# The q products of a fused attention and FFN block with both parts of x side by side in one 512-column operand

## The edit

The q products take the high part and the rest of x as one moving operand of two times 256 columns. The two results by the high weight stay apart in the left and right half of a PSUM bank, and the matmul with the rest of the weight goes to the left half; a step has four matmuls in place of six. When a product is done, ScalarE copies the right halves to a new buffer UQ, and VectorE adds the left halves to them. The square, the high part and the rest of q are then made from UQ and no longer from PSUM. These two operations are a new piece, `q_in`, put at the same step as `q_out` 0 and ahead of it. The PSUM tile is given back after the addition, and the attention waits for the rest of q by a semaphore of its own.

```diff
@@ schedule
         nxt, late = (("k", g, 0) if g > 1 else ("q", g + 1, 0)), 7 if g == 2 else 0
+        P.put(nxt, late, "q_in", g, 0)
         P.put(nxt, late, "q_out", g, 0)
         P.put(nxt, 3 + late, "q_out", g, 1, 1)
         P.put(nxt, 4 + late, "q_out", g, 2)
@@ build
+    UQ = at("UQ", [128, 2, T], F32, 57)
@@ tensor, product
+            elif name == "q":
+
+                both = XHL[:, :, step.k, 0:T]
+                for j in range(2):
+                    pe.matmul(two(ps[:, j, :]), hi[:, 128 * j:128 * j + 128], both, start=step.first, stop=False,
+                              skip_group_check=True)
+                for j in range(2):
+                    end = pe.matmul(ps[:, j, 0:T], lo[:, 128 * j:128 * j + 128], xh, start=False, stop=step.last,
+                                    skip_group_check=True)
@@ tensor, attn phase 0
-                    w.wait_ge(*out_done("q", g))
+                    w.wait_ge(S["q_lo"], g + 1)
@@ scalar
+            elif job == "q_in":
+                g = key
+                w.wait_ge(*product_done("q", g))
+                if g:
+                    w.wait_ge(S["q_lo"], g)
+                ac.activation(UQ[:, :, :], result("q", g)[:, :, T:2 * T], ACT.Copy).then_inc(S["q_copied"], 1)
             elif (job, phase) == ("q_out", 0):
                 g, b = key, key % 2
                 if g >= 2:
                     w.wait_ge(*full(use("k_sum", g - 1, 0)))
-                w.wait_ge(*product_done("q", g))
-                ps = q_result(g).rearrange("p (a n) -> p a n", n=64)
+                w.wait_ge(*out_done("q", g))
+                ps = flat(UQ[:, :, :]).rearrange("p (a n) -> p a n", n=64)
@@ vector
+            elif job == "q_in":
+                g = key
+                w.wait_ge(S["q_copied"], g + 1)
+                dv.tensor_tensor(UQ[:, :, :], result("q", g)[:, :, 0:T], UQ[:, :, :], ALU.add).then_inc(out_sem("q", g), 1)
             elif (job, phase) == ("q_out", 1):
...
-                dv.scalar_tensor_tensor(out=rev(QL[b], 0, rows), in0=q_result(g).rearrange("p (a n) -> p a n", n=64),
+                dv.scalar_tensor_tensor(out=rev(QL[b], 0, rows), in0=flat(UQ[:, :, :]).rearrange("p (a n) -> p a n", n=64),
                                         scalar=gqk[:, 0:1], in1=rev(QH[b], 0, rows), op0=ALU.mult,
-                                        op1=ALU.subtract).then_inc(out_sem("q", g), 1)
+                                        op1=ALU.subtract).then_inc(S["q_lo"], 1)
```

More of the change, by code:

```diff
@@ L439 @@
         "qn_sq", "kn_sq", "q_tok", "k_tok", "l_max", "l_exp", "l_sum", "gated", "ha_hi", "ob_hi",
-        "mv_ones", "grow", "zeros", "y_part", "y", "y_hi", "xo")
+        "mv_ones", "grow", "zeros", "q_copied", "q_lo", "y_part", "y", "y_hi", "xo")
 def build(nc, I, out):
@@ L648, in result @@
         return PG[turn(name, g) % 2]
-    def q_result(g):
-        return result("q", g)[:, 0, :]
     def product_done(name, g):
```

## The program it belongs to

```python
def rms_norm(x, g):
    x32 = x.astype(jnp.float32)
    y = x32 * lax.rsqrt(jnp.mean(x32 * x32, axis=-1, keepdims=True) + EPS)
    return (y * g.astype(jnp.float32)).astype(x.dtype)

def project(t):                                  # t: 256 tokens x 2048, 16 heads of 128
    q, k, v = jnp.split(t @ w_qkv, 3, axis=-1)
    sh = (t.shape[0], t.shape[1], NA_HEADS, HEAD_DIM)
    return rms_norm(q.reshape(sh), q_g), rms_norm(k.reshape(sh), k_g), v.reshape(sh)

q, k, v = project(h)
qc, kc, vc = project(hc)
...
s_lat = jnp.einsum('bqhd,bkhd->bhqk', qb, kb).astype(jnp.float32) * scale + bias
```

## Where the time went without the edit

| | us |
|---|---|
| median of 3 executions | 2547.02 (2546.99 to 2547.84) |
| profiled execution, span from first to last instruction | 2544.7 (the three executions timed took 2546.99 to 2547.84) |
| TensorE matmul busy (PE) | 2512.1 (99%) |
| VectorE busy (DVE) | 1621.3 (64%) |
| ScalarE busy (ACT) | 1250.3 (49%) |
| GpSimd busy (POOL) | 144.6 (6%) |
| share of TensorE in the chain that ended last | 94% |
| mean DMA rate | 201 GB/s |

### Its profile

The page is one execution under the profiler, slowest core; times in us unless marked ns, Lnnn a source line. Parts: engine busy times, 40 slices in busy tenths (PEclk is TensorE's granted clock), DMA queues, the critical chain, the costliest instruction groups (busy, mean ns, idle before and its releaser), DMA issues.

```text
span 2544.7 us, 34507 instructions
## 1 busy us (share of the span) xinstructions
PE 2512.1 (99%) x13608; PEld 2130.9 (84%) x13608; DVE 1621.3 (64%) x2365; ACT 1250.3 (49%) x1897; POOL 144.6 (6%) x148
## 2 busy tenths in 40 slices
PE   6999999999999999999999999999999999999999
PEld 2688899998888888888888898988888888888887
DVE  3567787886588886566665666665555554545554
ACT  3244433334465554355554555555566665544443
POOL 1001100000001110001110000001000000000000
PEclk9999999999999999999999999999999999999999
DMA  9953777775569885566665465556554555555555
GB/s 335 340 182 113 239 244 241 244 248 183 208 192 274 265 257 195 193 189 189 191 189 190 163 178 174 174 166 186 172 163 150 160 169 186 182 190 186 187 189 165
DMA packets 459104, 511.42 MB, mean 201 GB/s; under 512 B 36771, under 2 KB 327682, under 8 KB 458432
## 3 DMA queue, kind: packets, MB, share of 16 engines
q1 hardware_dynamic: 455936, 501.11, 62.1%
q0 software_dynamic: 2864, 8.11, 1.1%
q10 hardware_dynamic: 144, 0.02, 0.0%
HBM read 506.93 MB, written 2.22 MB: 200 GB/s over the span
## 4 chain that ended last, share of the span: by engine, by line
PE 94%; ACT 2%; DVE 1%; SPq 1%; issue 1%; DMA 1%; DVEq 0%; ACTq 0%
PE PG L925 17%; PE PG L927 17%; PE PG L926 17%; PE PG L915 13%; PE PG L918 6%; PE PG L934 4%; PE PG L936 4%; PE PG L935 4%; PE PS L1039 1%; PE PS L830 1%; SPq L745 1%; PE PG L846 1%; PE PS L1103 1%; ACT wh L1178 1%; PE PG L848 1%
## 5 line engine op out<-in xcount | busy, mean ns | idle before, releaser
L1573 DVE TENSOR_TENSOR wl<-raw,wh 128x1024 fp32r<-128x1024 f32 (+1 forms) x745 | 911.2, 1227 | 699.2 <-ACT wh L1178 697.4
L1178 ACT ACTIVATE wh<-raw 128x1024 fp32r<-128x1024 f32 (+1 forms) x745 | 786.2, 1057 | 863.5 <-PE PG L927 575.6
L915 PE MATMUL PG<-FHL,wh 128*128 128x512 f32 x1376 | 430.7, 396 | 2.4 <-DVE UP L1829 1.5
L925 PE MATMUL PG<-wh,HHL 128*128 128x512 f32 x832 | 331.2, 398 | 0.1
L927 PE MATMUL PG<-wl,HHL 128*128 128x512 f32 x832 | 324.8, 390 | 0.0
L926 PE MATMUL PG<-wh,HHL 128*128 128x512 f32 x832 | 324.1, 390 | 0.0
L918 PEld LDWEIGHTS PG<-FHL,wl 128*128 128x128 f32 x1376 | 256.2, 188 | 59.6
L918 PE MATMUL PG<-FHL,wl 128*128 128x256 f32 x1376 | 267.9, 278 | 0.0
L915 PEld LDWEIGHTS PG<-FHL,wh 128*128 128x128 f32 x1376 | 210.8, 189 | 5.2 <-issue 3.7
L927 PEld LDWEIGHTS PG<-wl,HHL 128*128 128x128 f32 x832 | 156.2, 188 | 33.6
L926 PEld LDWEIGHTS PG<-wh,HHL 128*128 128x128 f32 x832 | 156.5, 188 | 30.6
(11 more groups left out here) (402 smaller groups left out, 4216.4 us busy)
## 6 DMA issues: line engine op xcount, KB each, us to landing
raw<-in_w_in SPq DMA_DIRECT2D x208, 512.0 KB, 3.4
raw<-in_w_up SPq DMA_DIRECT2D x344, 256.0 KB, 3.4
raw<-in_w_ada SPq DMA_DIRECT2D x128, 512.0 KB, 5.1
raw<-in_w_down SPq DMA_DIRECT2D x84, 512.0 KB, 4.0
raw<-in_w_qkv SPq DMA_DIRECT2D x80, 512.0 KB, 4.6
first<-in_w_ada SPq DMA_DIRECT2D x78, 256.0 KB, 6.8
raw<-in_w_o SPq DMA_DIRECT2D x32, 512.0 KB, 3.7
raw<-in_w_in SPq DMA_DIRECT2D x64, 256.0 KB, 3.0
```

What stands on the lines that cost most here:

```text
L915: pe.matmul(to, hi[:, 128 * j:128 * j + 128], flat(FHL[:, step.k, :, :]), start=step.first, stop=False, skip_group_check=True)
L925: pe.matmul(dst, xh[:, cols], hi, start=step.first and j % per == 0, stop=False, skip_group_check=True)
L1178: ac.activation(wh[n % NSPL][:, 0:src.shape[1]], src, ACT.Copy).then_inc(S["hi"], 1)
L1573: dv.tensor_tensor(wl[n % NSPL][:, 0:x], src, wh[n % NSPL][:, 0:x], ALU.subtract).then_inc(S["lo"], 1)
```

## Timing with the edit

The kernel now needs 1.3% more time.

The kernel takes 2580.53 us after the change (2579.8 to 2581.42) against 2547.2 us before: 33.3 us slower, a ratio of 1.0129 with a 95% interval of 1.0117 to 1.014.

A forecast was written before the change was run, and what follows sets the result against it. TensorE was taken to set the time from about 160 to 612 us, with VectorE close behind. 2547.0 - 2.6 + 20 = 2564.4 us, taken slightly lower as 2563 us, between 2553 and 2569.

The forecast's parts named there:

- The direction, and the place of the loss: Kernel slower, chance 0.90: TensorE stalls at q's sums of squares because VectorE's addition runs late; 20 us lost.
- Its waits of 4.5, 4.8, 4.3, 2.5 and 2.9 us: TensorE's forecast stalls for q's square in groups 3 to 7, in that order.
- The gaps of 1.1 and 1.5 us in groups 6 and 7: Before the change, the subtraction for QL came this long after TensorE's sums; stalls of 2.5 and 2.9 us were forecast.
- the sum 2547.0 - 2.6 + 20: Whole kernel: time before, less 2.6 us from shorter q steps, plus 20 us of TensorE stalls, giving 2564.4 us.
- As VectorE catches up during each stall, I take slightly less: VectorE's backlog shrinks while TensorE stalls, so the forecast was lowered from 2564.4 to 2563 us.
- What the form (four matmuls in a step and not six) saves: In q products, a step falls from 0.72 to 0.70 us; 128 steps save 2.6 us.
- Groups 0 and 1 with 1 us together: Stalls in the first two groups of the neighbourhood attention: perhaps 1 us lost together.
- Group 2 with nothing: No loss in group 2, since its pieces of q stand seven steps later.
- The rival: VectorE reaches the addition before the sums are due, leaving only shorter q steps: 2544.4 us; chance of faster 0.04.
- Which wait it was: In groups 3 to 7, TensorE, issuing in order, waits before q's sums for the square that follows the late addition.

## Review

### Why the prediction was right in its direction and wrong in its size

The main cause of the 33.3 us: the new addition stands in VectorE's queue behind the split of a weight tile and the sums of `w_ada`; ScalarE stands before the square of q until the addition is done; and TensorE waits for what ScalarE would have done by then, 19.6 us in five k products. These products lost 13.0 us more, and about 11.8 of them because the granted clock is at half behind each wait. Putting the copy and the addition (together called the join here) one step earlier, ahead of that weight tile, brought the time from 2580.5 to 2553.6 us; putting all pieces of q seven steps later brought it to 2548.8 us.

- The direction, and the place of the loss: right. The prediction said that the addition runs where the rest of q was made before, several us after the sums of the squares are due on TensorE. Its waits of 4.5, 4.8, 4.3, 2.5 and 2.9 us (19.0 us) came out as 5.33, 4.65, 4.42, 2.02 and 3.15 us (19.6 us). With six matmuls in a step again and the join kept, the kernel took 2581.2 us, so the loss comes with the join. The sum is closer than its parts: the first wait is 0.8 us longer than forecast, and there VectorE also stood 1.11 us for the weight tile's high part. The gaps of 1.1 and 1.5 us in groups 6 and 7, between the sums and the making of the rest of q, are 1.19 and 1.70 us in the trace of before; this changes the sum by 0.3 us.
- The step that failed: the sum 2547.0 - 2.6 + 20 counted a wait at its own length. It had no term for TensorE's clock behind a wait. The k products of groups 3 to 7 lost 32.6 us, 19.6 us by waits and 13.0 us behind them, in stretches at a granted clock of 0.5, that is 1.2 GHz and not 2.4. With the waits filled by matmuls whose results are thrown away, the clock stayed at 1.00 in all five, these products gave back 11.8 of the 13.0 us, and the kernel took 2569.5 us in place of 2580.5. This term is what put the time outside the range; with it the sum is 2564.4 + 13.0 = 2577.4 us. The 3 us that are left are 1.3 us before the first q product, 1.0 us in group 2, and small misses in the waits and in what the four-matmul form saves.
- The clock and the skill: the Trainium skill's page "TensorE: Matmul & The Clock Gate", section "HAM oscillation — how this bites in real kernels", says that waits put the clock gate back to half rate and that the price is half of the throttled time. This case's trace agrees. The waits of the section's example are of about 3 to 5 us; here half rate followed a wait of 2.02 us too. The clocks of the five k products (0.86, 0.90 and three times 0.95 of 31.8 to 36.0 us) stand for 27 us at half, so 13.5 us by this estimate, against 13.0 us measured, with some of the half-rate time inside the waits.
- "As VectorE catches up during each stall, I take slightly less": wrong. The first wait was the longest that was measured, and none was shorter than its forecast by more than 0.5 us.
- What the form (four matmuls in a step and not six) saves: 2.6 us were forecast. The rows shown ahead as a q product are of the v product of group 2; in the q product of group 3 the starts at 267.66, 267.78 and 267.90 us give the same 0.12 us, so the step of 0.72 us stands. The q products of groups 3 to 7 did get shorter by 1.9 us together. With the form alone, and q not put together from its halves, the kernel took 2546.2 us against 2547.7, within the noise (0.9985 to 1.0003); three k products got longer by 1.5 us. In the first of them TensorE waits 0.5 us for the square, whose time is set by ScalarE's weight tile and its transfer, and not by the end of the q product. The other two show no wait that names a reason.
- Groups 0 and 1 with 1 us together: right (0.9 us). Group 2 with nothing: wrong, it lost 1.0 us, mostly by a wait of 0.79 us for attention weights from VectorE.
- The rival, that VectorE would be there in time and the kernel get faster, to 2544.4 us: it fell for this placement. With all pieces of q seven steps later the waits of groups 3 to 7 are gone, and the kernel took 2548.8 us against 2548.2, which is the same and not faster.
- Which wait it was: the prediction named the sums as what TensorE waits for. They were only the first thing to wait for. With the sums alone put six steps later the kernel still took 2580.1 us, because TensorE then waited 19.8 us for another copy (of transposed attention weights) that stands behind the square in ScalarE's queue. The Trainium skill's same page, section "Architectural detail: the array is 16× 32×32, not 1× 128×128", states that ScalarE's and VectorE's queues are strictly first in, first out; the trace agrees, ScalarE idling 4.08 us before the square with that copy behind it.

### What to carry to other kernels

Before an operation is added to a chain between engines, look up in the trace when the engine's queue gets to that place, not only how long the operation takes: an addition of 0.68 us, with its copy and the shorter products, cost 33 us in one place and nothing measurable in another. A consumer that is moved away from a late result doesn't help while another engine in the chain stands in order before it with other work behind. And price a wait of TensorE with the clock behind it: here k products with 19.6 us of waits lost 32.6 us.

### What the runs showed of the hardware that was not expected

A wait of 2.02 us was enough: behind it the clock was at half for about 3 us (worked out from the mean of 0.95 over 32.5 us), as it was behind waits of 4.42 and 3.15 us. Behind 5.33 and 4.65 us the stretches at half were longer, 10 and 7 us by the means 0.86 and 0.90. Behind a wait of about 1 us in group 1 the clock fell in some kernels and not in others, and the length of the wait alone does not decide it. The same window reads, in the kernel with filled waits (wait 1.04 us), in the one with all pieces of q later (0.94 us) and in the kernel after (0.94 us):

```profile
196.00:199.40 3.40, 3.40 (x13) 2.92 (x12) 2.51 (x13) 0.00 (x0) 0.00 (x0) 0.52 0.60 194
```

```profile
196.00:199.40 3.40, 3.40 (x13) 2.93 (x12) 2.72 (x13) 0.07 (x1) 0.00 (x0) 0.57 0.49 149
```

```profile
196.00:199.40 3.40, 3.40 (x21) 2.99 (x21) 2.96 (x10) 0.85 (x2) 0.00 (x0) 1.00 0.46 148
```

At half clock a 512-column matmul starts every 0.42 us and not every 0.23:

```profile
299.14 0.63 PE L943 MATMUL PG<-XHL,wh 128*128 128x512 f32 x1
299.56 0.63 PE L944 MATMUL PG<-XHL,wl 128*128 128x512 f32 x1
```
